# PEER stream on one core: the product of gelu and gates moves from Pool to DVE

## The edit

The multiplication leaves Pool's program and enters DVE's, with the same waits, operands and buffers. DVE makes the first block's product ahead of the loop, and in iteration j the product of block j + 1 before the searches, the routing step and the picks of that iteration. Pool keeps the gathers, with the same bound on how far they go for each j.

```diff
-            def weigh_block(j):
-                pool.wait_ge(S["gelu"], j + 1)
-                pool.wait_ge(s_G[(j // 8) % 2], 16 * (j // 16 + 1))
-                if j >= 3:
-                    pool.wait_ge(S["V"], j - 2)
-                ...
-                nc.gpsimd.tensor_tensor(W[:, j % 3, :]..., gelus[:, j % 4, :]..., g, ALU.mult).then_inc(S["W"], 1)
 ...
             for j in range(NB):
-                weigh_block(j)
                 issue(upto(j) - 3)
             issue(plan.total)
 ...
+            def weigh_block(j):
+                dve.wait_ge(S["gelu"], j + 1)
+                dve.wait_ge(s_G[(j // 8) % 2], 16 * (j // 16 + 1))
+                if j >= 3:
+                    dve.wait_ge(S["V"], j - 2)
+                ...
+                nc.vector.tensor_tensor(W[:, j % 3, :]..., gelus[:, j % 4, :]..., g, ALU.mult).then_inc(S["W"], 1)
 ...
+            weigh_block(0)
             for j in range(NB):
+                if j + 1 < NB:
+                    weigh_block(j + 1)
                 if j % 2 == 0 and j // 2 < SEARCH2:
                     search(first[2] + j // 2)
                 ...
                 picks(upto(j))
```

More of the change, by code:

```diff
@@ L1966, in hot @@
                                         ALU.is_equal).then_inc(S["hotB"], 1)
+            def weigh_block(j):
[3 more added lines that the diff above has]
+                    dve.wait_ge(S["V"], j - 2)
+                g = G[(j // 8) % 2].rearrange("p (e j t) -> p e j t", j=8, t=16)[:, :, j % 8, :]
+                nc.vector.tensor_tensor(W[:, j % 3, :].rearrange("p (e t) -> p e t", t=16),
+                                        gelus[:, j % 4, :].rearrange("p (e t) -> p e t", t=16), g,
+                                        ALU.mult).then_inc(S["W"], 1)
             def add_pick():
```

## What the kernel has to compute

```python
def one(xb):                      # 128 tokens, D = 1024
    ...
    sc, ci = lax.top_k(cand, PEER_TOPK)
    e = i1[ci // 16] * PEER_N_KEYS + i2[ci % 16]      # expert numbers
    gate = jax.nn.softmax(sc, axis=-1)
    ue, ve = u[e], v[e]
    act = jax.nn.gelu(jnp.einsum('thkd,td->thk', ue, xb), approximate=False)
    return jnp.einsum('thk,thkd->td', gate * act, ve)
```

## The kernel as it stood

| | before |
|---|---|
| median time | 4514.6 us |
| profiled execution, its own time | 4517.24 us |
| its span in the trace | 4515.4 us |
| PE busy | 3861.9 us (86%) |
| DVE busy | 3208.8 us (71%) |
| Pool busy | 1843.0 us (41%) |
| queue of the gathers | 671.13 MB for 640 picks |
| dot product of one pick on DVE, mean (L2008, ring) | 1300 ns |
| adding of one pick on DVE, mean (L1980, peer_acc) | 1357 ns |
| loads of u and v in both streams (L1545, L1550) | 512 loads of 512 KB |
| loads of G (L1556) | 16 of 1536 KB, 16 of 1024 KB |

### Its profile

How to read it: one execution, slowest core, us unless ns; L and a number is a source line. 1 busy time by engine, 2 the same in 40 slices (tenths; PEclk the granted TensorE clock), 3 DMA queues, 4 the chain that set the end, 5 groups by cost and what they waited for, 6 DMA issues and landing times. The chain is left out here.

```text
span 4515.4 us, 44793 instructions
## 1 busy us (share of the span) xinstructions
PE 3861.9 (86%) x15617; PEld 2556.1 (57%) x15617; DVE 3208.8 (71%) x5492; ACT 956.0 (21%) x2696; POOL 1843.0 (41%) x1285
## 2 busy tenths in 40 slices
PE   6985689898579999899999996888957889889887
PEld 4875667556454445454444443676856556556554
DVE  5868678376998997797777772053899976667663
ACT  2324422111221111121111112231122111111111
POOL 4226357000464555465555541210045444444441
PEclk7997899999789999999999998989988999999998
DMA  3110056533239999999999991202535999999995
GB/s 127 61 43 1 1 175 207 180 146 127 84 131 366 407 419 414 413 410 419 415 418 417 413 405 56 91 1 95 200 128 226 417 417 419 416 415 417 420 417 208
DMA packets 343679, 1189.70 MB, mean 263 GB/s; under 512 B 24160, under 2 KB 163616, under 8 KB 256416
## 3 DMA queue, kind: packets, MB, share of 16 engines
q0 software_dynamic: 92160, 671.13, 35.6%
q1 hardware_dynamic: 247552, 502.08, 30.0%
q10 hardware_dynamic: 3744, 13.63, 0.8%
HBM read 1135.27 MB, written 51.48 MB: 263 GB/s over the span
## 5 line engine op out<-in xcount | busy, mean ns | idle before, releaser
L2167 PE MATMUL peer_bank<-h,peer_work 128*128 128x512 f32 x2560 | 1199.9, 617 | 187.1 <-POOL peer_work L1644 187.0
L1626 POOL DMA_INDIRECT ring<-in_uv,peer_idx x508 | 729.1, 1435 | 840.8 <-DVE peer_idx L1942 440.9
L2167 PEld LDWEIGHTS peer_bank<-h,peer_work 128*128 128x128 f32 x2560 | 505.1, 199 | 763.9 <-issue 537.3
L2008 DVE CUSTOM_DVE_ANT_0 ring<-ring,peer_fb 128x1024 f32<-128x1024 f32 x508 | 660.2, 1300 | 30.5 <-DMA ring<-in_uv,peer_idx 29.1
L1644 POOL TENSOR_TENSOR peer_work<-ring,peer_work 128x384 f32<-128x384 f32 (+1 forms) x256 | 254.4, 994 | 794.5 <-ACT ring L1740 432.3
L2158 PE MATMUL peer_bank<-peer_fTD,peer_work 128*128 128x384 f32 (+1 forms) x2048 | 572.1, 432 | 0.0
L2158 PE MATMUL peer_bank<-peer_fTD,h 128*128 128x384 f32 (+1 forms) x2048 | 571.8, 433 | 0.0
L1980 DVE SCALAR_TENSOR_TENSOR peer_acc<-ring,peer_wts,peer_acc 128x1024 f32<-128x1024 f32 x313 | 424.6, 1357 | 204.8 <-ACT peer_wts L1708 204.6
L2158 PEld LDWEIGHTS peer_bank<-peer_fTD,peer_work 128*128 128x128 f32 x2048 | 389.1, 190 | 203.8 <-issue 61.9
L2158 PEld LDWEIGHTS peer_bank<-peer_fTD,h 128*128 128x128 f32 x2048 | 389.0, 190 | 201.5 <-issue 59.3
L1740 ACT ACTIVATE ring<-peer_bank 128x384 f32<-128x384 f32 (+1 forms) x256 | 111.7, 437 | 1426.5 <-PE peer_bank L2158 1424.2
(11 more groups left out here) (277 smaller groups left out, 5077.5 us busy)
## 6 DMA issues: line engine op xcount, KB each, us to landing
h<-in_vb SPq DMA_DIRECT2D x256, 512.0 KB, 9.0
h<-in_uT SPq DMA_DIRECT2D x128, 512.0 KB, 9.6
peer_work<-in_uT SPq DMA_DIRECT2D x128, 512.0 KB, 8.0
peer_work<-in_wqm SPq DMA_DIRECT2D x96, 512.0 KB, 4.2
att_ada<-in_ada_w SPq DMA_DIRECT2D x40, 1024.0 KB, 5.0
gd<-peer_work SPq DMA_DIRECT2D x40, 1024.0 KB, 3.8
peer_work<-gd SPq DMA_DIRECT2D x16, 1536.0 KB, 32.7
peer_work<-gd SPq DMA_DIRECT2D x16, 1024.0 KB, 27.0
```

The lines of the kernel that those rows point to most:

```text
L1626: nc.gpsimd.indirect_dma_start(ring[plan.slot[p]], None, core.dram[f"uv{layer}"], bass.IndirectOffsetOnAxis(ap=idx[:, g % 2, k:k + 1], axi ...
L2008: nc.vector.tensor_tensor_reduce(u, u, fb[g % 2][:], 1.0, 0.0, ALU.mult, ALU.add, dots[:, g % 2, k:k + 1]).then_inc(S["dot"], 1)
L2167: last = nc.tensor.matmul(bank[:, 2 * d + half, :], W[:, j % 3, d * P:(d + 1) * P], v_slot[j % 4][:, half * 512:half * 512 + 512], start=( ...
```

## On the chip

Run time stayed within half a per cent, up by 0.44%.

| | before | after |
|---|---|---|
| median time | 4514.6 us (4511.91 to 4525.67) | 4535.44 us (4528.37 to 4536.45) |
| ratio, 95% interval | | 1.0044 (1.0032 to 1.0055) |
| span of the profiled execution | 4515.4 us | 4534.4 us |

The account below looks back on a forecast made before the run. The prediction took the DMA engines as the limit in both streams, with bytes unchanged, and added only some 4 us at the start of layer 0's stream: 4514.6 + 4 = 4519 us, range 4494 to 4552 us.

Parts of the forecast that it names:

- The DMA engines are the limit, the bytes stay, PE's waits belong to the loads of gates: Both streams: DMA share 1.02 at 416 or 417 GB/s, bytes unchanged; PE's 187.0 us in 32 waits, one per load.
- 256 products on DVE, some 100 us of work, cost nothing where DVE is idle: DVE in both streams: 0.4 us per product, 0.4 us a block back from faster adds; free where 30 per cent idle.
- The new wait for gelu adds little, since ACT ties picks to PE already: DVE's picks: ACT's order already ties them to PE's blocks, so waiting for gelu adds little; no size given.
- DVE's stand of some 15 us at each load is bridged by the ring's eight slots: DVE at each load of gates: the new wait holds picks back some 15 us, which the eight slots should bridge.
- Gathers freed from the wait meet full queues: Pool's gathers no longer wait for gates, but go into DMA queues already full; no gain counted.
- The start of layer 0 loses 3 to 5 us: Start of layer 0's stream, DVE 99 and PE 100 per cent busy: DVE's product and stops cost PE 3 to 5 us.
- The sum, 4519 us: Whole kernel: 4514.6 + 4 = 4519 us, the 4 us for the exposed start of layer 0's stream.
- the way to clearly slower: DVE, stopped at each of 32 loads, frees slots late, 1 us each, about 4550 us; chance of slower 0.38.

## Afterwards

### Why the prediction was right in its range and wrong in its sum

The main cause of the loss: DVE, which alone frees the slots of the gathers, now stands at each load of gates (430 us in 30 stands), and behind each stand the gathers restart one by one, at DVE's pace, so that the DMA engines, the limit of both streams, run short. In layer 1, which has 14.7 of the 21 us, they moved 336 GB/s from 4 to 8 us behind the product and 378 from 8 to 12, against 426 and 420 before; in layer 0 311 and 388, against 411 and 417. Where DVE did its picks ahead of the product at every eighth block and Pool held its gathers back until that product was made, two gathers went out at once behind the gates, and layer 1's stream was back at 1025.7 us (1025.1 before the change, 1039.8 with it). With 28 of the 32 loads of gates left out of both kernels, the two took 4394.26 and 4392.88 us; with them 4514.6 and 4535.44 us.

- *The DMA engines are the limit, the bytes stay, PE's waits belong to the loads of gates.* Right in the main. The changed kernel moves the same 1189.70 MB, and its loss is a lower rate, 404 to 413 GB/s in most slices of layer 1's stream, where it was 415 to 420. PE's waits for the product grew from 187.0 to 201.8 us. The 32 waits of the kernel before were 15 in layer 0 and 17 in layer 1, some of them under 1 us, and so not quite one for each load.
- *256 products on DVE, some 100 us of work, cost nothing where DVE is idle.* Nearly right. They took 125.3 us, and DVE's busy time still fell from 3208.8 to 3199.7 us, as its other operations ran faster without Pool's product beside them: 134.4 us came back, 0.52 us a block, where 0.4 us was counted. With an extra product of the same size on DVE, and Pool's kept, the kernel took 4519.08 against 4514.14 us, ratio 1.0013 (1.0004 to 1.0023). Without the loads the moved product cost nothing that could be measured.
- *The new wait for gelu adds little, since ACT ties picks to PE already.* Right where PE has no long waits: the kernels without the loads are 1.4 us apart. And behind the gates DVE was busy all of the first 8 us in the changed kernel, so that the hole there is not a wait for gelu. It need not hold where PE waits long for something else: with the gates loaded four blocks earlier in both kernels DVE stood at them only twice, its waits for gelu were 730.9 us (243.7 in the changed kernel), and the changed kernel took 4622.62 us against 4586.89 us.
- *DVE's stand of some 15 us at each load is bridged by the ring's eight slots.* This is the step that failed. The length was right: 14.3 us measured. But all eight slots are filled and landed by the end of the stand (in one stand of layer 1 the gathers' queue had 93.4% of the DMA engines at first and 5.9% in the last 4 us), and what keeps a full DMA full is the next gather, not the landed ones. With nothing but DVE's wait for gates added to the kernel before, it took 4565.2 us, 54 us more. There Pool's product also stood behind a gather that waits for DVE, as the trace shows behind one load, which the changed kernel does not have; its share of the 54 us was not measured.
- *Gathers freed from the wait meet full queues.* Pool's freedom is worth nothing in this change: with Pool held until each product was made, the changed kernel took 4536.43 us. The reason is another one, though: while DVE stands no slot comes free, and a free Pool has nothing to issue. Where DVE does its picks ahead of the stand Pool's freedom is harmful: 4616.5 us with Pool free, 4529.15 us with Pool held.
- *The start of layer 0 loses 3 to 5 us.* Not seen as such. From 1400 to 1700 us PE was busy 284.4 us against 286.2 before, with 764 matmuls against 765; the loss comes with the loads, 6.7 us in layer 0's stream and 14.7 us in layer 1's, where DVE has the most idle time.
- *The sum, 4519 us*, was 16 us short: the term of the stands was put at zero, and the two streams grew 21 us, 0.7 us for each of 30 stands. The term stood in the text as the way to clearly slower, slots freed late, 1 us for each of 32 loads, 4550 us, and the range held because it took that way in. The hole behind a load is of that size, 0.49 MB or an estimated 1.2 us in layer 0 and 0.57 MB or an estimated 1.4 us in layer 1. In layer 1 the holes of 12 loads, an estimated 17 us, account for the growth of 14.7 us; in layer 0 those of 11 loads, an estimated 13 us, are twice the growth of 6.7 us.

Left open: what makes up for half of the holes in layer 0, and why layer 0's stream is 13.3 us longer than before in the kernel with the picks first and Pool held, where layer 1's is not. An extra product on DVE, with Pool's kept, made layer 0's stream 4.4 us longer (1403.0 us).

### What to carry to other kernels

Before a wait is moved to another engine, look at what that engine releases: here the wait went from the engine that issues gathers to the one that frees their slots, with the same length, and turned a stand behind which several free slots were ready into one in which none came free. Where DMA is the limit, ask what can be issued in the first 10 us behind each stand, not how much lies in the buffers; a mean over 870 us (410 against 417 GB/s) barely shows a hole of 90 GB/s that is 4 us long. And an "earlier" load on a shared queue is not free: it is ahead of something else.

### What the runs showed of the hardware

Loads of gates issued four blocks earlier made the kernel before 1.64 per cent slower. Their median time to landing went from 28.8 to 33.1 us, that of the v loads, issued by the same engine, from 9.0 to 12.5 us (at most 57.2), and PE waited 249.9 us for v. The Trainium skill, "DMA: Bandwidth & Descriptors", section "Queues, rings and completion order", says that each DMA engine takes the descriptors of one issuer's ring in ring order; the late v loads agree with that. SyncE itself stood too: of its v loads, the one that took longest to issue took 39.4 us, against 30.8 us in the kernel before and 0.33 us in the median of both.

The DMA engines gave the two queues the same number of packets and not the same share of time. In 8 us of a stand of layer 1 in the changed kernel (4048 to 4056 us) the gathers' queue moved 430 packets, 3.14 MB, in 93.4% of the engines' time, and SyncE's queue, with 1 MB of gates waiting in it, 428 packets, 0.22 MB, in 9.1%.

Pool's elementwise product slows DVE beside it. In the kernel with only DVE's wait added, with Pool's product starting 0.29 us ahead, one dot product of DVE took 2.03 us; in the changed kernel, with no product on Pool, it takes 1221 ns in the mean, and the product itself 490 ns on DVE where Pool took 994 ns. The Trainium skill, "SBUF — State Buffer", section "SBUF: two separate sides", has the shared port pair of DVE and GpSimd as an exclusive lock for the whole instruction, for a DVE operation with two inputs in SBUF against a GpSimd operation that reads SBUF. By that rule the dot product would start when Pool's 1.24 us end, 0.95 us late, and take an estimated 2.17 us in all; the trace's 2.03 us agrees roughly.

During PE's stands at the gates in layer 1 the granted clock fell, and in the first 4 us of work behind the 12 stands it was 0.50 to 0.54 in both kernels, the 1.2 GHz level (in layer 0 it stayed at 1.00 behind some). Behind the two loads of layer 1 shown above the first value_block took 6.68 us before and 6.54 us in the changed kernel, where others took 3.60 us.
